# Sums of a norm one block later, splits of weight tiles behind the additions

### What is the reference?

```python
def rmsnorm_2(x, gain=None):
    xf = x.astype(F32)
    y = xf * lax.rsqrt(jnp.mean(xf * xf, axis=-1, keepdims=True) + NORM_EPS)
    ...

def second_block(x, positions, norm_gains, ...):
    h = x
    for i in range(DEPTH_2):
        ...
        u = rmsnorm_2(h, norm_gains[i, 0])
        ...                                  # y = retention, conformer_conv or gla of u
        h = h + rmsnorm_2(y, norm_gains[i, 1])
        u = rmsnorm_2(h, norm_gains[i, 2])
        h = h + rmsnorm_2(sq_relu_mlp(u, mlp_w_up[i], mlp_w_down[i]), norm_gains[i, 3])
    return h

def conformer_conv(u, w_in, b_in, w_dw, ...):
    a, gate = jnp.split(u @ w_in + b_in, 2, axis=-1)
    h = a * jax.nn.sigmoid(gate)
    ...                                      # 31 taps over the tokens, one filter per channel
    h = jax.nn.silu(layernorm(h, ln_gain, ln_bias))
    return h @ w_out + b_out
```

### What was edited?

In the stages with `outer` 3 TensorE multiplies the ones by the sum of squares at block (3, 3) and not at (3, 2), in dn.k at (1, 2) and not at (1, 0). VectorE makes the additions of a norm in a row, with the split of one tile behind them and not between; ScalarE makes the high half of another tile ahead of the squares. The splits of the tiles due at positions 20, 24 and 28 of these stages are made at positions 28, 29 and 30. VectorE's split at the third chunk goes to the fourth. The first groups are taken out at (3, 3), (3, 5) and (3, 7) and not all at (3, 3). In c.in the convolution's chunk 0 comes one block later and chunk 1 one block later (two positions at the group's end), the pivot four blocks later, and what follows the pivot goes behind the stage. In g.r one split goes behind the last gate.

```diff
--- before.py
+++ after.py
@@ -428,7 +428,7 @@
                     if j == 0:
                         p.wait_ge(h_lo.sem, h_lo[n, k])
                 for j, k in gemm(name, R67, R67, 0, 2048, None if n is None else lower):
-                    if n is not None and (j, k) == ((3, 2) if st.outer else (1, 4) if name[:2] == "f2" else (1, 0)):
+                    if n is not None and (j, k) == ((3, 3) if st.outer else (1, 4) if name[:2] == "f2" else (1, 2) if name == "dn.k" else (1, 0)):
                         total(n)
                     if n is not None and j == 0:
                         if k == 0 and n in h_first.value:
@@ -1011,7 +1011,7 @@
         def due(name, j, k, late):
 
             if ST[name].outer:
-                return (0, 1, 2) if (j, k) == (3, 3) else (j,) if j > 2 and k == 7 else ()
+                return {(3, 3): (0,), (3, 5): (1,), (3, 7): (2, 3)}.get((j, k), (j,) if j > 3 and k == 7 else ())
             if k != ST[name].kc - 1 or (late and j == 0):
                 return ()
             return (0, 1) if late and j == 1 else (j,)
@@ -1030,9 +1030,17 @@
                 return (8, 16, 24)
             if name in ("xo0", "xo1"):
                 return (0, 4, 24, 28)
+            if name == "g.r":
+                return (28,)
             if name in APART:
                 return (4 * st.kc - 4,)
+            if st.outer == 3 and name != "f1.0.in":
+                return (20, 24, 28)
             return (0,) if name in ("xq0", "xq1", "f2.0.in", "f2.1.in") else ()
+
+        def beyond(name, x):
+
+            return (4 * x - 92,) if 28 <= x < 31 and ST[name].outer == 3 and name != "f1.0.in" else ()
 
         def behind(name):
 
@@ -1045,7 +1053,7 @@
             early = name in ("ab.o", "dn.o") or name in ("xo0", "xo1") and j > 1
             return b // 4 + 4 if early else None
 
-        CONV_AT, PIVOT_AT = ((6, 2), (6, 7)), (7, 3)
+        CONV_AT, PIVOT_AT = ((6, 3), (7, 0)), (7, 7)
         MEM_PARTS = ((12, 0), (14, 0), (16, 0), (18, 0))
 
         def first_gain(c):
@@ -1075,6 +1083,8 @@
                     b, x0 = st.block + x * st.width - behind(name), x - behind(name) // st.width
                     if b and b % 4 == 0 and x0 >= skip and x0 not in ahead(name):
                         lo(b // 4 + 4)
+                    for y in beyond(name, x):
+                        lo((st.block + y) // 4 + 4)
                     yield j, k
                     if n is not None and not st.outer and (j, k) == (0, 3):
                         add_squares(n, 3)
@@ -1093,15 +1103,15 @@
                         chunk(c)
                 else:
                     for c in range(8):
-                        chunk(c, t + c // 2 - 2 if c in (4, 6) or c == 2 and n - 1 in POST else None)
+                        chunk(c, t + c // 2 - 2 if c in (4, 6) or c == 3 and n - 1 in POST else None)
                     lo(t + 2)
                 add_squares(n, 1)
                 add_squares(n, 2)
+                if n == 0:
+                    lo(4)
+                add_squares(n, 3)
                 if n:
                     lo(t + 3)
-                else:
-                    lo(4)
-                add_squares(n, 3)
                 for j, k in walk(name, None, 16 if n else 0):
                     yield j, k
 
@@ -1942,8 +1952,6 @@
                     if (j, k) == (3, 1):
                         v.memset(HP3[:, :, 0:15], 0.0).then_inc(V.sem, V.up())
                         v.memset(HP3[:, :, 271:288], 0.0).then_inc(V.sem, V.up())
-                    if (j, k) == (7, 5):
-                        less_pivot()
                     for x in due("c.in", j, k, True):
                         if x == 0:
                             v.wait_ge(s_rst, 14)
@@ -1958,6 +1966,7 @@
                                 at = c % 2 * 1024 + half * 256
                                 v.scalar_tensor_tensor(HP3[:, 2 * c + half, 15:271], z[:, cc(half)], pc("cbin", 2 * c + half),
                                                        sg[:, at:at + 256], ALU.add, ALU.mult).then_inc(c_hp.sem, c_hp.give(2 * c + half))
+                less_pivot()
                 take(2)
                 take(3)
                 taken(3)
@@ -2128,6 +2137,7 @@
                         scaled_to("g.r", j, RG)
                 gate(3)
                 rest(3)
+                lo((ST["g.r"].block + 28) // 4 + 4)
                 for j, k in to_post("g.o", 18):
                     pass
                 return post_norm(18, 2, 1, gain)
@@ -2169,8 +2179,10 @@
                     b = st.block + x * st.width
                     if b and b % 4 == 0 and x >= skip and x not in ahead(name):
                         hi(b // 4 + 4)
+                    for y in beyond(name, x):
+                        hi((st.block + y) // 4 + 4)
                     yield j, k
-                    if n is not None and (j, k) == ((3, 2) if st.outer else (1, 3) if name[:2] == "f2" else (0, 7)):
+                    if n is not None and (j, k) == ((3, 2) if st.outer else (1, 3) if name[:2] == "f2" else (1, 1) if name == "dn.k" else (0, 7)):
                         root(n)
 
             def walk_new(name, n, chunk):
@@ -2186,10 +2198,10 @@
                     if n and (c in (4, 6) or c == 2 and n - 1 in POST):
                         hi(t + c // 2 - 2)
                     chunk(c)
+                if n:
+                    hi(t + 2)
                 square(n, 0, X[:, hc(0)])
                 square(n, 1, X[:, hc(1)])
-                if n:
-                    hi(t + 2)
                 square(n, 2, X[:, hc(2)])
                 square(n, 3, X[:, hc(3)])
                 if n:
@@ -2808,14 +2820,12 @@
                                 z = sg[:, c % 2 * 1024 + half * 256:c % 2 * 1024 + half * 256 + 256]
                                 t = a.activation(z, z, ACT.Sigmoid, bias=pc("cbin", 8 + 2 * c + half))
                             t.then_inc(c_sig.sem, c_sig.give(c))
-                    if (j, k) in ((6, 3), (7, 0)):
+                    if (j, k) in ((6, 6), (7, 4)):
                         take(j - 6)
-                    if (j, k) == (7, 4):
-                        a.wait_ge(c_piv.sem, c_piv["sum"])
-                        a.activation(pivot, BK[7][:, 0:256], ACT.Copy, scale=1.0 / 256).then_inc(c_pivot.sem, c_pivot.give("p"))
-                    if (j, k) == (7, 6):
-                        a.wait_ge(c_dev.sem, c_dev[0])
-                        square_of(0, 2)
+                a.wait_ge(c_piv.sem, c_piv["sum"])
+                a.activation(pivot, BK[7][:, 0:256], ACT.Copy, scale=1.0 / 256).then_inc(c_pivot.sem, c_pivot.give("p"))
+                a.wait_ge(c_dev.sem, c_dev[0])
+                square_of(0, 2)
                 for c in (2, 4):
                     freed(("ccv", c))
                     freed(("ccv", c + 1))
@@ -2928,6 +2938,7 @@
                         high(2)
                 silu(3)
                 high(3)
+                hi((ST["g.r"].block + 28) // 4 + 4)
                 logs()
                 for j, k in to_post("g.o", 18):
                     pass
```

### What does the profiler show before the change?

How to read it: one execution, slowest core, us unless ns; L and a number is a source line. 1 busy time by engine, 2 the same in 40 slices (tenths; PEclk the granted TensorE clock), 3 DMA queues, 4 the chain that set the end, 5 groups by cost and what they waited for, 6 DMA issues and landing times. The chain is left out here.

```text
span 2614.6 us, 49833 instructions
## 1 busy us (share of the span) xinstructions
PE 2566.8 (98%) x21502; PEld 2479.1 (95%) x21502; DVE 1766.4 (68%) x2245; ACT 1373.9 (53%) x1827; POOL 0.2 (0%) x4
## 2 busy tenths in 40 slices
PE   9999999999999999999999999999999999999998
PEld 9999999999998999999899999799989999999998
DVE  7668767656668756777756876478455875756774
ACT  5546655454468465545445544365465554456543
POOL 0000000000000000000000000000000000000000
PEclk9999999999999999999999999999999999999999
DMA  7554445555543344555534555645533555544553
GB/s 271 180 192 159 174 145 206 194 193 194 194 162 118 119 156 145 204 195 179 192 138 154 192 192 182 171 166 194 194 140 125 188 192 182 185 153 154 175 195 131
DMA packets 135162, 456.01 MB, mean 174 GB/s; under 512 B 20512, under 2 KB 26272, under 8 KB 134816
## 3 DMA queue, kind: packets, MB, share of 16 engines
q1 hardware_dynamic: 134800, 452.69, 50.2%
q10 hardware_dynamic: 144, 0.14, 0.0%
HBM read 450.15 MB, written 2.62 MB: 173 GB/s over the span
## 5 line engine op out<-in xcount | busy, mean ns | idle before, releaser
L281 PE MATMUL B<-R,WH 128*128 128x256 f32 x10432 | 2025.4, 279 | 19.0 <-DVE WL L1069 5.0
L281 PEld LDWEIGHTS B<-R,WH 128*128 128x128 f32 x10432 | 1656.3, 188 | 34.8 <-issue 15.6
L1064 DVE TENSOR_TENSOR WL<-SL,WH 128x1024 fp32r<-128x1024 f32 x835 | 1005.4, 1223 | 587.0 <-ACT WH L2159 585.7
L281 PE MATMUL B<-R,WL 128*128 128x256 f32 x4480 | 1237.8, 277 | 0.0
L2159 ACT ACTIVATE WH<-SL 128x1024 fp32r<-128x1024 f32 x835 | 861.5, 1053 | 447.2 <-PE B L281 422.2
L281 PEld LDWEIGHTS B<-R,WL 128*128 128x128 f32 x4480 | 844.9, 189 | 0.0
L281 PE MATMUL B<-RB,WH 128*128 128x256 f32 x1984 | 547.9, 276 | 0.3 <-DVE WL L1064 0.3
L281 PE MATMUL B<-RB,WL 128*128 128x256 f32 x1728 | 477.0, 276 | 0.0
L281 PEld LDWEIGHTS B<-RB,WH 128*128 128x128 f32 x1984 | 372.4, 188 | 0.6 <-DVE WL L1064 0.5
L281 PEld LDWEIGHTS B<-RB,WL 128*128 128x128 f32 x1728 | 324.3, 188 | 0.0
L281 PE MATMUL B<-WH,R 128*128 128x512 f32 x480 | 157.0, 398 | 0.0
(11 more groups left out here) (301 smaller groups left out, 1397.0 us busy)
## 6 DMA issues: line engine op xcount, KB each, us to landing
SL<-in_w SPq DMA_DIRECT2D x835, 512.0 KB, 3.3
CP<-in_cp SPq DMA_DIRECT2D x5, 768.0 KB, 6.2
BIG<-c_hp SPq DMA_DIRECT2D x12, 284.0 KB, 5.1
c_hp<-BIG SPq DMA_DIRECT2D x4, 288.0 KB, 5.9
PG<-c_hp SPq DMA_DIRECT2D x4, 284.0 KB, 5.5
PG<-in_mem SPq DMA_DIRECT2D x1, 1024.0 KB, 7.1
PK<-in_pk SPq DMA_DIRECT2D x1, 614.5 KB, 9.6
XG<-in_xT SPq DMA_DIRECT2D x1, 512.0 KB, 7.9
```

Of the source, the lines that this page charges most:

```text
L281: return p.matmul(o, left, right, start=first, stop=final, skip_group_check=True)
L1064: v.tensor_tensor(WL[t % NRAW][:, :], SL[t % NRAW][:, :], WH[t % NSPL][:, :].bitcast(F32), ALU.subtract).then_inc(s_lo, 1)
```

### How fast was the old version?

| | value |
|---|---|
| median of three runs | 2615.3 us |
| profiled execution | 2616.35 us |
| its span | 2614.6 us |
| TensorE busy | 2566.8 us (98%) |
| VectorE busy | 1766.4 us (68%) |
| ScalarE busy | 1373.9 us (53%) |
| mean granted clock of TensorE | 0.996 |
| splits of a tile, low half | 835, 1223 ns each |
| splits of a tile, high half | 835, 1053 ns each |

### Did it help?

Change in run time: +0.13%.

The kernel after takes 2619.14 us (median of 20 runs, 2616.26 to 2625.02) against 2615.51 us before (20 runs, 2612.97 to 2617.60): ratio 1.0013, interval 1.0007 to 1.0019. It is slower by 3.6 us; 11.5 us of gain were forecast.

What follows compares the result with a forecast made beforehand. TensorE, busy 2566.8 of 2614.6 us, was taken to set the end, so only its waits could be won: 9.5 + 2.5 + 0.5 = 12.5 us, less about 1 us, gave 11.5 us and 2603.8 us, range 2600 to 2609.

Steps and rivals of the forecast that it cites:

- the moved splits: Splits of three tiles, now behind the root: still ready several blocks before their use, with banks freed earlier; no us counted.
- The way to the other side: Three splits behind the root pile up with evacuations: TensorE waits about 2 us in eight stages, about 2620 us; slower 0.03.
- The sums: Norms' additions, high half and splits reordered: 9.5 us from waits for the sum, 2.5 us from low parts.
- waits for the sum: TensorE's ten waits for a norm's sum of squares, 9.5 us together, at most 1.2 us each; nearly all counted.
- a low part: TensorE's seven waits for a low part, 3.7 us; split moved one chunk on, 2.5 us counted as won.
- waits that come back: Deduction from the 12.5 us sum for waits reappearing elsewhere: about 1 us.
- The gate of g.r: Behind g.r, taking a split away from the last gate should give perhaps 0.5 of 0.9 us.
- the later pivot: In the convolution: costs nothing, as VectorE waits 2.97 us for TensorE before it takes the next one.

### Why was the prediction wrong?

The forecast was 2603.8 us, a gain of 11.5 us; the kernel took 2619.14 us against 2615.51 us before.

- **The main cause.** ScalarE's high halves of three weight tiles, moved by two to eight blocks to behind the norm's root, stood there behind the high parts of the groups, and those wait for VectorE. With only these high halves put back to their old places, two of them ahead of the root, and everything else of the change kept, the kernel took 2605.36 us (0.9954 of before). In the kernel after TensorE waits 2.5 us for a tile in each of the four up stages, 10 us in all; with the high halves put back, no wait is left there.
- **The mechanism.** ScalarE and VectorE each work in their own order. In m3.up ScalarE made the first two moved high halves from 2449.80 on, after the high part of group 0; VectorE took out group 1 only behind the low halves that these released; the third came at 2455.14, behind the high part of group 1; that of the tile for block 48 at 2461.27, behind group 3. Before, ScalarE made the first two in the time ahead of the root, ahead of every group. The Trainium skill says the same of the queues, in "PSUM — Partial Sum Buffer", section "Engine vs sequencer instructions": those of ScalarE and VectorE are strictly first in, first out. The trace agrees: no high half passes the group ahead of it, though ScalarE is idle for 2.8 us before the high part at 2454.60.
- **The step that failed.** The prediction gave the moved splits no price: the three behind the root "are still ready several blocks before their use". In m3.up their low halves were done at about 2452.1, 2453.2 and 2457.4, one to three blocks before their use (an estimate from the steady pace of TensorE's products, 0.68 us a block), so TensorE did not wait for them, but with little room; the wait is for the tile after them, the one for block 48. The prediction looked neither at ScalarE's order nor at the next tile in the queue. That tile had little room even before: its low half was done about 2462.0, and TensorE came to it about half a microsecond later (an estimate from the steady pace of its products). In the kernel after the low half was done 1.6 us later, at 2463.57, and TensorE, with its wait for the sum gone, was there at 2461.11, an estimated 1.5 us sooner.
- **The way to the other side that was named** was this one, a pile-up of splits and evacuations, with about 2 us in each of eight stages and 2620 us, at a chance of 0.03 for a slower kernel. It came with 2.5 us in four stages. That the time is so near 2620 us is partly luck: the rest came from c.in and from a lower clock, which were not in that sum. The chain of two engines that decides it could have been read from the profile before.
- **The sums were right in kind, and too large.** The forecast gave nearly all of the 9.5 us of waits for the sum and 2.5 of the 3.7 us for a low part, 12.0 us, less 1 us for waits that come back. Both kinds went, to 0.3 us and to none. With these steps alone the kernel took 2607.0 us, 8.7 us less than before; new small waits took most of the rest, the longest of them 1.6 us for a chunk of g.qk.
- **The gate of g.r** was to give 0.5 us. TensorE's wait there is 0.73 us before and after, and about 9 us later TensorE now waits 0.5 to 0.6 us for a tile's low half, in all five kernels measured here in which this split is behind the gate and in none of the other three. So the term gave nothing and cost about as much as it was to win.
- **A second loss was not seen.** In c.in the forecast looked only at the later pivot, which it called free; no run shows a cost of it. It gave no price to taking groups 0 to 2 out one by one, and that cost 4.4 us there: with the groups together again the kernel took 2614.87 us, and with groups and splits both put back 2605.75 us. TensorE then hardly waits for the copies of the taps (4.1 us after, in two waits; 0.3 us with both back). The first wait, 2.2 us, starts on VectorE: with groups 0 and 1 apart, splits that wait for ScalarE stand between them, and the convolution's first inputs are written 7.1 us behind the root and not 4.4 us. Why the second, 1.8 us for a later pair of chunks, arises was not isolated.
- **The sum of the parts.** From 2615.5 us, -8.7 for the sums, +7.4 for the splits and +4.3 for the groups give 2618.5 us; 2619.1 us were measured. That it fits so well is partly chance, for the parts are not independent: putting back the high halves alone won 13.8 us, both halves only 7.4 us, and with the high halves early, late low halves and groups one by one win about 0.5 us in each up stage.

### What carries over to other kernels?

Where two engines hand tiles to each other, moving work of one "behind" an event has to be checked in the order of both: ask what stands ahead of it in its own queue, and what that waits for. Here work that needed no other engine's result, a copy from a loaded buffer, did best ahead of the first instruction that waits. And follow a delayed queue to the first thing that is needed from it, which may be one that was not moved.

### What was not expected of the hardware?

The same wait of 2.5 us cost more in some of the up stages (m0.up to m3.up) than in others. In the profiled execution of the kernel after the granted clock, as a mean over 60 us of each up stage, stayed at 1.00 in m0.up and m1.up and fell to 0.97 in m2.up and m3.up; from the root of these stages to that of the next norm 2.16 and 2.09 us were lost against 3.11 and 3.67 us. With groups 0 to 2 taken out together again and all else as after (2614.87 us), the waits were as long, and the clock was 0.97 in m0.up, m1.up and m3.up (3.65, 3.65 and 3.71 us lost) and 1.00 in m2.up (1.45 us). So a wait of this length may or may not bring the lower clock, and where it does, about 1 to 2.3 us are added. With the splits moved alone in the kernel before (2623.59 us) the waits for a tile were 1.8 us, and the clock fell behind two of the four, in m2.up and m3.up. The waits of 1.2 us in the up stages before left the clock at 1.00.
